# Reordered units and waits, and a finer head, in an eight-core encoder layer

### What is the reference?

```python
xn = rmsnorm(x, norm_mix)
p = einsum('btd,de->bte', xn, w_in)          # D = 1024, all columns of three head groups
qa, ka, va, qb, kb, vb, qc, fc, ic, gc = split(p)
# A: stick-breaking attention over all earlier frames (a cumulative product per row)
w = where(mask, exp(log_sigmoid(z) + later), 0);  oa = w @ va
# B: banded softmax attention, own chunk and 8 before;  C: gated linear recurrence over chunks
ob = softmax(qb @ kb.T / 8 + bias) @ vb
oc = rmsnorm(hgrn2(qc, kc, ic, log_f)) * silu(gc)
h = x + concat(oa, ob, oc) @ w_o
y = h + relu(rmsnorm(h) @ w_up)**2 @ w_down
```

### What was edited?

The change has these parts.

- The head works in five parts of 1, 1, 2, 2 and 2 slices of 128 channels, where it had four of 2. The tokens' pieces are issued by ScalarE on its own queue (three at once, the others after the splits of the first two parts), the weights' pieces still by SyncE. ScalarE runs one small `Copy` before it waits for anything loaded.
- The key units of block 2 stand ahead of the forget and value units of block 1. The turns of A's scores are spaced 0, 2, 4, 6 from a start at least 8 turns after the block before (0, 2, 4, 5 in block 0). The split of block 3's tokens is one turn earlier.
- Turning the heads is a function of its own, `turn_heads`, which in units that begin new weights or new tokens runs in the middle of the unit and no longer ahead of it.
- On VectorE, `forget` runs ahead of A's scan in the same turn.
- In the mixing stage, ScalarE makes the copy `Ax` ahead of `take_turned`, and sums the last squares between `take_high(0)` and `take_high(1)`; VectorE splits ring piece 1 later; TensorE makes `outputs(2)` ahead of the last waits.

```diff
-    units += [(GB, 1, 0), (GB, 1, 1), (GK, 1, 0), (GK, 1, 1), (GB, 2, 0), (GB, 2, 1)]
-    units += [(GF, 1, e) for e in range(H)] + [(GV, 1, 0), (GV, 1, 1)]
-    for b in range(2, NB):
-        units += [(GK, b, 0), (GK, b, 1)] + [(GF, b, e) for e in range(H)] + [(GV, b, 0), (GV, b, 1)]
+    units += [(GB, 1, 0), (GB, 1, 1), (GK, 1, 0), (GK, 1, 1), (GB, 2, 0), (GB, 2, 1), (GK, 2, 0), (GK, 2, 1)]
+    for b in range(1, NB):
+        if b > 2:
+            units += [(GK, b, 0), (GK, b, 1)]
+        units += [(GF, b, e) for e in range(H)] + [(GV, b, 0), (GV, b, 1)]
...
+    a_first = [at[GK, 0, 1] + 3]
+    for b in range(1, NB):
+        a_first.append(max(at[GK, b, 1] + 3, a_first[-1] + 8))
     for i, (b, q, g) in enumerate(a_pairs):
-        a_turn[at[GK, b, 1] + 3 + (2 if b < NB - 1 else 1) * (q * H // 2 + g)] = i
+        a_turn[a_first[b] + {0: (0, 2, 4, 5), NB - 1: (0, 1, 2, 3)}.get(b, (0, 2, 4, 6))[i % H]] = i
...
+    head_parts = [slice(0, 1), slice(1, 2), slice(2, 4), slice(4, 6), slice(6, 8)]
...
-                        (2 if b <= 2 else 5, "split0"), (3 if b <= 2 else 6, "split1")):
+                        ({1: 2, 2: 2, 3: 4}.get(b, 5), "split0"), ({1: 3, 2: 3, 3: 5}.get(b, 6), "split1")):
...
-        for j in range(4):
-            load_x_quarter(j)
-            load_piece(0, j)
+        for j, s in enumerate(head_parts):
+            sp.dma_start(wst[0][:, s, :], a["w_in"][LOADS[0], :, s, :]).then_inc(w0_loaded[j], 16)
...
+        def load_x(j):
+            s = head_parts[j]
+            act.dma_start(xst[0][:, s, 0:C0], a["x0"][:, s, :]).then_inc(x0_loaded[j], 16)
+
+        for j in range(3):
+            load_x(j)
+        act.wait_ge(init, 2)
+        nc.scalar.activation(lexp[:, :], mhalf[:, 0:H], ACT.Copy)
         act.wait_ge(gcol_loaded, 16)
-        for j in range(4):
+        for j in range(NH):
             split_x(0, j)
+            if j + 3 < NH:
+                load_x(j + 3)
             split_w(0, j)
...
+            if u - 2 in f_of:
+                forget(u - 2)
             i = a_turn.get(u - 1)
             if i is not None:
...
-            if u - 2 in f_of:
-                forget(u - 2)
...
-        def beside(u):
+        def turn_heads(u):
...
+                    if kk == 4:
+                        turn_heads(u)
                     if kk == 4 and not early:
                         beside(u)
...
+            if turn == LEVELS - 1:
+                act.wait_ge(a_ready, through(LEVELS - 1))
+                nc.scalar.activation(Ax[:, :, :], psA[0][:, :, :], ACT.Copy).then_inc(crossed, 1)
             take_turned(turn - 1)
...
         join.take_high(act, 0)
+        sum_squares(2)
         join.take_high(act, 1)
-        sum_squares(2)
...
-                ring.split_dve(dve, 1)
         evacuate(1, 0, 2)
+        ring.split_dve(dve, 1)
...
+        outputs(2)
         pe.wait_ge(nmax_ready, NUNIT - 1)
...
         join.turn(1)
-        outputs(2)
```

More of the change, by code:

```diff
@@ L167, in project @@
     HEAD = 3
+    head_parts = [slice(0, 1), slice(1, 2), slice(2, 4), slice(4, 6), slice(6, 8)]
+    NH = len(head_parts)
     START = 11
@@ L250, in project @@
     x_loaded = [[sem(f"x_loaded{i}_{j}") for j in range(2)] for i in range(2)]
-    x0_loaded = [sem(f"x0_loaded{j}") for j in range(4)]
+    x0_loaded = [sem(f"x0_loaded{j}") for j in range(NH)]
+    w0_loaded = w_loaded[0] + [sem("w0_last")]
     nat0_loaded = sem("nat0_loaded")
@@ L308, in x_parts, with w_parts @@
     def x_parts(b, j):
-        return j + 1 if b == 0 else 4 + 2 * (b - 1) + j + 1
+        return j + 1 if b == 0 else NH + 2 * (b - 1) + j + 1
+    def w_parts(k, j):
+        return j + 1 if k == 0 else NH + 4 * (k - 1) + j + 1
     def job_ps(n):
@@ L382, in load_x @@
                 load_x_half(b, j)
-        def load_x_quarter(j):
-            s = slice(2 * j, 2 * j + 2)
-            sp.dma_start(xst[0][:, s, 0:C0], a["x0"][:, s, :]).then_inc(x0_loaded[j], 16)
         def load_x_half(b, j):
@@ L555, in split_x @@
                 act.wait_ge(x_loaded[b % 2][j], 16 * ((b + 1) // 2))
-            w = 2 if b == 0 else 4
-            for k in range(w * j, w * j + w):
+            for k in range(KD)[head_parts[j] if b == 0 else slice(4 * j, 4 * j + 4)]:
                 last = nc.scalar.activation(xhi[b % 2][:, k, 0:cols(b)], xst[b % 2][:, k, 0:cols(b)], ACT.Copy,
@@ L562, in split_w @@
         def split_w(k, j):
-            z, s = SLOT[k], slice(2 * j, 2 * j + 2)
-            act.wait_ge(w_loaded[z][j], 16 * sum(1 for q in range(k + 1) if SLOT[q] == z))
+            z, s = SLOT[k], slice(2 * j, 2 * j + 2) if k else head_parts[j]
+            if k:
+                act.wait_ge(w_loaded[z][j], 16 * sum(1 for q in range(k + 1) if SLOT[q] == z))
+            else:
+                act.wait_ge(w0_loaded[j], 16)
             nc.scalar.activation(whi[z][:, s, :], wst[z][:, s, :], ACT.Copy).then_inc(whi_ready, 1)
@@ L620, in evacuate @@
             last.then_inc(act_evac, 1)
+        def load_x(j):
[5 more added lines that the diff above has]
+        nc.scalar.activation(lexp[:, :], mhalf[:, 0:H], ACT.Copy)
         act.wait_ge(gcol_loaded, 16)
-        for j in range(4):
+        for j in range(NH):
             split_x(0, j)
+            if j + 3 < NH:
+                load_x(j + 3)
             split_w(0, j)
             act.wait_ge(xhi_ready, j + 1)
-            k = slice(2 * j, 2 * j + 2)
+            k = head_parts[j]
             nc.scalar.activation(xs[:, k, 0, :], xhi[0][:, k, OWN:C0].bitcast(F32), ACT.Copy).then_inc(xs_high, 1)
@@ L693, in _ @@
         act.wait_ge(unit_done, NU)
-        act.wait_ge(wlo_ready, 4 * len(LOADS))
+        act.wait_ge(wlo_ready, w_parts(len(LOADS) - 1, 3))
         act.wait_ge(av_done, NAV)
@@ L729, in split_w @@
         def split_w(k, j):
-            dve.wait_ge(whi_ready, 4 * k + j + 1)
-            s, z = slice(2 * j, 2 * j + 2), SLOT[k]
+            dve.wait_ge(whi_ready, w_parts(k, j))
+            s, z = slice(2 * j, 2 * j + 2) if k else head_parts[j], SLOT[k]
             nc.vector.tensor_tensor(wlo[z][:, s, :], wst[z][:, s, :], whi[z][:, s, :].bitcast(F32), ALU.subtract
@@ L959, in beside @@
                 last.then_inc(turned, 1)
+        def beside(u):
             for b, step in prep.get(u, []):
@@ L1053, in head @@
         def head():
-            for j in range(4):
+            for j, part in enumerate(head_parts):
                 pe.wait_ge(xlo_ready, x_parts(0, j))
@@ L1062, in head @@
                         pe.wait_ge(xs_low, j + 1)
-                    for kk in (2 * j, 2 * j + 1):
+                    for kk in range(KD)[part]:
                         for p, (xa, wa) in terms(t):
@@ L1066, in head @@
                                            kk == 0 and p == 0, kk == KD - 1 and p == 2)
-                    if j == 3:
+                    if j == NH - 1:
                         last.then_inc(unit_done, 1)
@@ L1089, in _ @@
                     if first and kk % 2 == 0:
-                        pe.wait_ge(wlo_ready, 4 * k + kk // 2 + 1)
+                        pe.wait_ge(wlo_ready, w_parts(k, kk // 2))
                     for p, (xa, wa) in terms(u):
@@ L1348, in _ @@
             if turn == LEVELS - 1:
-                act.wait_ge(a_ready, through(LEVELS - 1))
-                nc.scalar.activation(Ax[:, :, :], psA[0][:, :, :], ACT.Copy).then_inc(crossed, 1)
                 sum_squares(0)
```

### Where does the old version spend its time?

One profiled execution on the slowest core, in us unless ns is written; L12 is line 12 of the kernel. 1 busy time (PEld: TensorE's weight loads), 2 busy tenths in 40 slices (PEclk: granted clock), 3 DMA queues, 4 the chain that ended last, 5 costly groups with the idle time before them and its releaser, 6 DMA issues.

```text
span 770.7 us, 12938 instructions; the slowest of 8 cores (758.6 to 770.7 us)
## 1 busy us (share of the span) xinstructions
PE 735.0 (95%) x5136; PEld 660.3 (86%) x5136; DVE 422.6 (55%) x834; ACT 329.5 (43%) x629; POOL 105.5 (14%) x159
## 2 busy tenths in 40 slices
PE   6888998997999999999999999998999999999998
PEld 4676768887798797989889798787999999999998
DVE  4547464454637273554727467667457666654351
ACT  4734642423243343443435244444256556553330
POOL 0001121231222221222222122100100000000000
PEclk9999998999899999999999999999899999999999
DMA  8956721506030302003020036901336545546650
GB/s 243 294 161 201 227 68 47 183 1 192 0 111 0 110 2 82 29 4 107 1 83 1 0 118 186 339 4 56 110 111 200 206 169 181 203 165 190 214 185 15
DMA packets 34812, 92.44 MB, mean 120 GB/s; under 512 B 3296, under 2 KB 19552, under 8 KB 29760
## 3 DMA queue, kind: packets, MB, share of 16 engines
q1 hardware_dynamic: 34752, 91.61, 37.1%
HBM read 83.59 MB, written 8.01 MB: 119 GB/s over the span
## 4 chain that ended last, share of the span: by engine, by line
PE 79%; DVE 2%; DMA 1%; issue 1%; ACT 1%; SPq 0%; POOL 0%; DVEq 0%; ACTq 0%; POOLq 0%
PE p_psP L289 23%; PE m_psZ L1916 13%; PE m_psW L1916 13%; PE p_psP L1094 11%; PE p_psO L1018 2%; PE p_psW L1006 2%; PE p_psZ L994 2%; PE p_psS L970 2%; PE m_psA L1571 1%; DMA scratch_b<-p_ob 1%; PE m_psO L1599 1%; PE p_psT L958 1%; PE p_psK L982 1%; PE m_psW L1586 1%; PE m_psZ L1528 1%
## 5 line engine op out<-in xcount | busy, mean ns | idle before, releaser
L289 PE MATMUL p_psP<-p_whi,p_xhi 128*128 128x512 f32 x320 | 130.0, 406 | 0.0
L289 PE MATMUL p_psP<-p_whi,p_xlo 128*128 128x512 f32 x320 | 126.9, 397 | 0.0
L289 PE MATMUL p_psP<-p_wlo,p_xhi 128*128 128x512 f32 x320 | 126.6, 396 | 0.0
L92 ACT ACTIVATE r_whi<-r_wst 128x1024 fp32r<-128x1024 f32 x72 | 73.8, 1048 | 46.6 <-DMA r_wst<-in_w_ff 46.6
L1094 PE MATMUL p_psP<-p_xhi,p_whi 128*128 128x256 f32 (+1 forms) x288 | 86.6, 301 | 5.0 <-DVE p_ob L783 3.5
L99 DVE TENSOR_TENSOR r_wlo<-r_wst,r_whi 128x1024 fp32r<-128x1024 f32 x72 | 85.9, 1219 | 0.0
L1094 PE MATMUL p_psP<-p_xhi,p_wlo 128*128 128x256 f32 (+1 forms) x288 | 84.0, 292 | 0.0
L1094 PE MATMUL p_psP<-p_xlo,p_whi 128*128 128x256 f32 (+1 forms) x288 | 83.5, 290 | 0.0
L289 PEld LDWEIGHTS p_psP<-p_whi,p_xlo 128*128 128x128 f32 x320 | 60.6, 190 | 14.4
L289 PEld LDWEIGHTS p_psP<-p_whi,p_xhi 128*128 128x128 f32 x320 | 60.9, 190 | 13.9 <-issue 1.2
L289 PEld LDWEIGHTS p_psP<-p_wlo,p_xhi 128*128 128x128 f32 x320 | 61.1, 191 | 12.8
(11 more groups left out here) (310 smaller groups left out, 1769.1 us busy)
## 6 DMA issues: line engine op xcount, KB each, us to landing
r_wst<-in_w_ff SPq DMA_DIRECT2D x36, 1024.0 KB, 5.0
p_wst<-in_w_in SPq DMA_DIRECT2D x32, 512.0 KB, 10.3
p_nat<-in_np SPq DMA_DIRECT2D x14, 512.0 KB, 3.7
p_xst<-in_xp SPq DMA_DIRECT2D x14, 512.0 KB, 5.8
e_bias<-in_bias SPq DMA_DIRECT2D x2, 1280.0 KB, 11.4
scratch_b<-p_ob SPq DMA_DIRECT2D x6, 256.0 KB, 2.3
e_kvB<-scratch_b SPq DMA_DIRECT2D x1, 1536.0 KB, 7.2
p_xst<-in_x SPq DMA_DIRECT2D x4, 288.0 KB, 7.3
```

The lines of the kernel that those rows point to most:

```text
L92: self.nc.scalar.activation(self.whi[z][:, e, :, :], self.wst[z][:, e, :, :], ACT.Copy).then_inc(self.whi_ready, 1)
L289: return nc.tensor.matmul(bank(n)[0:rows(units[n]), :], lhs, rhs, start=start, stop=stop)
```

### How fast was the old version?

| what | value |
|---|---|
| profiled execution, its own time | 772.52 us |
| its span, slowest core (core 6) | 770.7 us |
| spans of the eight cores | 758.6 to 770.7 us |
| PE busy | 735.0 us (95%) |
| VectorE, ScalarE, GpSimd busy | 422.6, 329.5, 105.5 us |
| granted clock, mean on core 6 | 0.982 |
| DMA share in 12 to 20 us and 20 to 28 us | 1.02 and 0.98 |
| granted clock, 115 to 120 and 120 to 125 us | 0.70 and 0.62 |
| granted clock, 190 to 195 and 195 to 200 us | 0.71 and 0.61 |
| granted clock, 540 to 545 us | 0.52 |

### What was expected?

TensorE was taken to bound the kernel, busy 735 of 770.7 us. Terms of 1.5 + 4 + 4.5 + 1 + 1.5 = 12.5 us off the profiled 772.5 us gave 760 us, range 752 to 768.

### Faster or slower?

Run time went down by 1.5%.

| what | before | after |
|---|---|---|
| time, median | 770.44 us (10 runs) | 759.08 us (12 runs) |
| ratio to before, 95% interval | | 0.9849, [0.9818, 0.988] |
| profiled execution, its own time | 772.52 us | 758.23 us |
| spans of the eight cores | 758.6 to 770.7 us | 749.5 to 756.4 us |
| PE busy on the slowest core | 735.0 us (95%) | 728.8 us (96%) |

The forecast was 760 us.

A forecast was written before the change was run, and what follows sets the result against it.

The forecast's parts named there:

- the order of the units: Blocks 1 and 2: with two key units between, the longest TensorE wait, behind a store queued after a weight load, goes: 4.5 us.
- the head: Kernel start: earlier table load and one-slice first chunk bring the first product from 10.6 to about 7.7 us; 1.5 us counted.
- the turning of the heads: TensorE's 3.4 and 2.5 us waits for head tiles: turning mid-unit removes the shorter and half the longer, 4 us.
- the mixing stage: TensorE's 1.5 us wait for the mixed tile shrinks by about 1 us.
- the clock: Half-clock stretches after TensorE's waits lose about 1.7 to 2 us each; one such loss counted as given back, 1.5 us.
- The way to a slower kernel: Block 3's tokens late, head's two queues delaying each other: two new waits of about 3 us with half clock, 779 us.

### Why the prediction of 760 us was nearly right, and its parts were not

The forecast was 760 us, by a sum of 12.5 us. Measured were 759.08 us, 11.4 us under the 770.44 of before. The direction, the size and the range (752 to 768) held. Of the five terms, one (the order of the units) was about right, two (the head and the turning of the heads) were too large, and two (the mixing stage and the clock) too small.

**The main cause of the gain.** Two reorderings each take away one place where TensorE idled and then ran at half clock. The edits of the mixing stage, made alone on the kernel before, gave 765.5 us beside 770.61: 5.1 us by the medians, 6.0 by the ratio 0.9922. The order of the units (key units of block 2 ahead of the forget units of block 1, with the spacing of A's scores that goes with it), put back alone in the changed kernel, gave 765.1 us instead of 759.08: 6.0 us. Each of these is uncertain by some 2 us; together they are all of the 11.4 us. All cores show it: mixing took 68.9 us (median) before and 63.2 or 63.3 on each core after; and the granted clock in 180 to 210 us was 0.89 to 0.94 on all eight cores before and 1.00 on all eight after.

**The head: 1.5 us predicted, none found.** The step was that a first product nearly 3 us sooner leaves half of that behind the head. The product did come sooner (7.9 us instead of 10.6), but with the old head put back the time was 758.01 us, no more than with the new one. The unit behind the head waits for its weights, which ScalarE splits only behind its squares of the natural-order tokens. These begin when the tokens' bytes are there, at 21.0 us, where they began at 20.7; the unit began at 28.0 us, where it began at 28.4 (medians of the cores). On core 3 of after, TensorE was through with the head at 24.9 us and stood idle for 3.15 us. On core 1 the head itself took the time back: TensorE idled 1.1 us for the second weight piece, and its products came every 0.43 us until 16.7 us, and every 0.23 us from there, where in the kernel before that changed at 14.6 us (the granted clock reads 1.00 in 12 to 20 us of both). The prediction had named the squares and cut 2.9 to 1.5 us for them; it should have cut all of it. The DMA share was 1.02 in 12 to 20 us and 0.98 in 20 to 28 us already, so issuing the tokens from a second engine brings the bytes no sooner. The Trainium skill, page "DMA: Bandwidth & Descriptors", section "Issuing engines are not separate DMA queues", says that DMAs started by ScalarE, SyncE or GpSimd run on the same 16 DMA engines and interleave; the trace agrees, with a DMA share of 1.00 to 1.03 from 10 to 20 us when two queues were issuing.

**The turning of the heads: 4 us predicted, about 1 found.** The step was that TensorE's waits of 3.4 and 2.5 us for the tiles to be turned are saved when the turning moves to the middle of the unit. Put back alone, the old turning cost 1.0 us (760.04 us), and the intervals overlap. What took the waits' place: the same VectorE chain that makes the tile also frees the PSUM bank that the unit wants, and TensorE then waited 2.1 and 1.5 us for that. For the 2.1 us the profile names no releaser, but its times do: VectorE's last read of the bank ended at 116.7 us and the product began at 116.8; before, VectorE had the tile ready at 117.9 and TensorE went on at 118.1, both from a product that ended at 114.7.

**The order of blocks 1 and 2: 4.5 us predicted, 6.0 found, clock included.** This step held in what it took away: the 4.5 us wait of the slowest core is gone. On the other seven cores it had been 1.0 to 3.2 us; the rest of the gain is the clock that no longer falls behind it. Its mechanism is shown in part. I had named ScalarE's wait for a store queued behind the 2 MB weight load, 8.6 us on the slowest core. With the old order put back, but those stores on another queue, ScalarE's wait (7.1 us in this kernel) was gone, and with it TensorE's wait behind it; yet the time only went from 765.1 to 763.9 us. TensorE still waited 3.3 us for GpSimd's difference behind VectorE's scan, and its clock still fell on seven of eight cores. With VectorE's weight splits thinned as well, 2.5 us of the wait stayed, and the kernel took 762.1 us. But these kernels also had `forget` ahead of the scan, another part of the change. In the kernel before, TensorE's wait for the difference was only 1.3 to 1.8 us, and from block 1's first forget unit to the first state product it took 43.2 us, against 44.7 with the order put back. So the earlier `forget` probably makes that wait longer in the old order, some 1.5 of the 6.0 us are its cost, and what moving the stores alone would give in the kernel before stays open. The new order also changes the length of TensorE's own units: a key unit's 24 products of 512 columns take 5.6 us (12 take 2.79 in the chain of before), a forget unit's 24 take 2.85. That the chain needs the longer units beside it is an inference: no run changed the length of the units alone, and none changed the order without the spacing of A's scores. That the order and spacing carry the gain is shown, also without the earlier `forget`: with `forget` put back the kernel took 756.8 us.

**Mixing: 1 us predicted, 5.7 us of the stage found with its clock.** The step was to price the wait for the mixed tile at part of its own length, 1.5 us. On the one core of before that kept its clock the stage took 65.7 us, so the idle time and the smaller edits are worth 65.7 - 63.2 = 2.5 us, and the clock up to 3.2. The trace of before had this in the window behind the wait: granted clock 0.52 and 0.80 in 540 to 550 us, where 25 and 37 products ran in 5 us instead of 44, some 3.4 us of lost work (5 us x 0.48 + 5 us x 0.20). Moving `outputs(2)` alone into that wait gave 4.7 us of the stretch and left a clock of 1.00.

**The clock: 1.5 us predicted for all, up to 3.2 us found in the mixing stage alone.** This is the term that was mis-sized most. The prediction saw that a slow stretch follows each such wait, but counted one and left the one in the mixing stage out. One slow stretch costs 1.6 to 3.2 us here, and two places had one. Core 3 of before idled the same 1.55 us in the mixing stage and kept its clock: 574.9 - 509.2 = 65.7 us, against 67.3 on two and 68.9 on five cores that lost it. In the old order with the stores moved, one core kept the clock through the same 3.3 us wait, and took 41.3 us from block 1's first forget unit to the first state product where the other seven took 42.9 to 44.1. The Trainium skill, page "TensorE: Matmul & The Clock Gate", part 1, section "What's actually happening", gives the two levels as 1.2 and 2.4 GHz; the traces agree, with 13 products in 5 us at a granted clock of 0.51 where 25 ran at 1.00. The same section says that the number of products at the lower level, there at a kernel's start, varies between runs of one kernel; here it differed in mid-kernel between the cores of one run, under the same wait.

That the sum came out right is luck, as errors cancelled: 1.5 + 3 = 4.5 us too much for the head and the turning, and 12.5 - 5.5 = 7 us given to mixing, order and clock, where 5.1 + 6.0 = 11.1 were found. It was also taken off the profiled execution's 772.5 us; off the median of 770.44 it would have given 757.9. The way to a slower kernel, at 779 us, does not follow from its own terms: two waits of 3 us with 1.7 to 2 us of clock each are about 10 us, which on top of 760 are 770. Neither came: the changed kernel has no new wait for block 3's tokens.

### What carries over to other kernels?

Where TensorE is 95% busy, price an idle stretch together with the granted clock of the 5 to 10 us behind it: here a wait of 1.5 us and the slow clock behind it were worth 4.7 us. The move that put independent products into such a wait carried most of the stage's gain, 4.7 of 5.7 us; whether shortening the wait alone would have kept the clock was not run. And before a wait is counted as saved, look for what else the same chain releases (a PSUM bank, a buffer); before a load is split finer, look whether the DMA engines are already full and what the next unit waits for. A part put back alone is measured beside all the others: here the order's 6.0 us hold a cost that the earlier `forget` has in the old order.

### What did the runs show of the hardware that was not expected?

- The same wait in the same program brings the slow clock on some cores and not on others: on seven of eight with 3.3 us of idle time (old order, stores moved), and on seven of eight in the mixing stage of before, where core 3 kept its clock. This is probably part of why the cores' spans differ by 12 us before (758.6 us on the core with a mean clock of 0.993, 770.7 us on the one with 0.982) and by 7 us after (749.5 to 756.4 us), and the kernel's time is that of the slowest.
- A single idle stretch of 0.8 us (the wait for `Ax`, with `outputs(2)` alone moved) left the clock at 1.00 on all cores.
- Of two waits in one stall, taking away the first (0.9 to 3.2 us, by putting the stores on ScalarE's queue in the old order) gave 0.9 us (44.7 to 43.8): the second stayed at 3.3 us, or grew to it from 2.8, and brought the slow clock all the same on seven of eight cores.
